# Two ada tiles and their gate moved into the first projections; the sample's kernel matrix assembled from DRAM to DRAM

## What was changed

The order of ada tiles, the first gate, and the way to w0.

Ada tiles 4 and 5 leave the place before the context's Y; the ada tiles are now multiplied after the projection steps 1, 3, 7, 11 and 15, with tiles 8 and 9 both after step 15. The first gate goes behind step 4, and its store and loads on SyncE behind those of `xj`. `W0R` is no longer stored: 16 copies take the same rows from `kern` to `w0` in DRAM, once the first gate has been evicted; `w0` has another layout, `[128, 2, 8, 4, 128]`. VectorE waits for the last Y product of the context instead of that store before it writes `vgT[0]`. The order in the ring, the points up to which GpSimd loads, and the steps at which it adds the bias to `xj` follow.

```diff
--- before.py
+++ after.py
@@ -25,6 +25,8 @@
            ("proj", 11): (7,), ("proj", 13): (8,), ("proj", 15): (9,), ("J", 0): (10,),
            **{("w1", max(3 * b - 27, b - 3)): (b,) for b in range(11, 31)}, ("w1", 64): (31,)}
 
+ADA_AT = ((4, 5), (6,), (7,), (8, 9))
+ADA_P = {1: (0,), 3: (1,), 7: (2,), 11: (3,), 15: (4, 5)}
 J_BEGIN = (list(range(8)), [0, 1, 2, 3, 8, 9, 10, 11])
 J_LAG = (0, 1)
 J_MOD = (7, 10)
@@ -76,7 +78,7 @@
         self.wz = tmp("wz", [8, 128, 2, 8, 128], BF16)
         self.wy = tmp("wy", [8, 128, 2, 8, 128], BF16)
         self.kern = tmp("kern", [8, 128, 2, 240], BF16)
-        self.w0 = tmp("w0", [128, 64, 128], BF16)
+        self.w0 = tmp("w0", [128, 2, 8, 4, 128], BF16)
         self.u = tmp("u", [2, 8, 128, 8, 128], BF16)
         self.v = tmp("v", [2, 8, 128, 8, 128], BF16)
         self.hs = tmp("hs", [128, 8, 1024], BF16)
@@ -126,14 +128,13 @@
     t = [(("ada", w), dr.w_ada[w], 4096) for w in range(4)]
     t += [(("ua", w), dr.w_ua[w], 4096) for w in range(2)]
     t += [((0, "ub"), dr.w_ub[0], 4096)]
-    t += [(("ada", w), dr.w_ada[w], 4096) for w in range(4, 6)]
     for hf in range(2):
         t += [((hf, "glu", w), dr.w_glu[w], 4096) for w in range(2)]
         for w in range(4):
             t += [((hf, "ga", w), dr.w_ga[w], 2048), ((hf, "pa", w), dr.w_pa[w], 2048),
                   ((hf, "gb", w), dr.w_gb[w], 2048), ((hf, "pb", w), dr.w_pb[w], 1024)]
             if hf == 0:
-                t += [(("ada", 6 + w), dr.w_ada[6 + w], 4096)]
+                t += [(("ada", a), dr.w_ada[a], 4096) for a in ADA_AT[w]]
         t += [((hf, "out", w), dr.w_out[w], 4096) for w in range(2)]
         if hf == 0:
             t += [((1, "ub"), dr.w_ub[0], 4096)]
@@ -243,24 +244,27 @@
     ua(1, 3, 6)
     pair("w0", 7)
     ua(1, 6, 8)
-    use("ada2", 0, 0, 2)
-    banks, turn = (0, 1, 2, 3, 4, 5, 6, 7), 0
+    banks, turn = (0, 1, 2, 3, 4, 5), 0
     for gb in range(8):
+        if gb == 4:
+            banks, turn = (0, 1, 2, 3, 4, 5, 6, 7), 0
         use("Y", 0, 2 * gb, 2 * gb + 2)
         use("ub", 0, gb, gb + 1)
     for gb in range(8):
         use("Z", 1, 4 * gb, 4 * gb + 4)
         pooling(0, gb, gb + 1)
     pooling(0, 8, 9)
-    use("gt", 0, 0, 1)
     use("fin", 0, 0, 2)
     for hf in range(2):
         use("glu", hf, 0, 16)
         for p in range(16):
             for j in (0, 2, 1, 3):
                 use("proj", hf, 4 * p + j, 4 * p + j + 1)
-            if hf == 0 and p % 4 == 3:
-                use("ada2", 0, 2 + p // 4, 3 + p // 4)
+            if hf == 0:
+                for k in ADA_P.get(p, ()):
+                    use("ada2", 0, k, k + 1)
+                if p == 4:
+                    use("gt", 0, 0, 1)
             if hf == 1 and 8 <= p < 12:
                 use("out", 1, 2 * (p - 8), 2 * (p - 8) + 2)
         use("out", hf, 8 * hf, 16)
@@ -523,7 +527,7 @@
                 e.wait_ge(*full_at("Y", hf, 2 * before + 1))
             sw, s = (s5w[0][gb % 4], s5w_in[gb % 4]) if hf == 0 else (s5w[1][0], s5w_in[0])
             if hf == 1:
-                ld(sw[:, 3], dr.w0[:, 8 * gb:8 * gb + 8, :], s)
+                ld(sw[:, 3].rearrange("p (s g) c -> p s g c", s=2), dr.w0[:, :, gb], s)
             ld(sw[:, 0:2], dr.wy[gb], s)
             ld(sw[:, 2], dr.u[hf, gb], s)
 
@@ -592,21 +596,13 @@
             store_v(0, gb)
         for gb in range(4, 8):
             load_z(gb)
-        e.wait_ge(w0_in, 1024)
-        ld(dr.w0, W0R[:], w0_out)
         e.wait_ge(*full_at("Y", 0, 15))
         ld(RS[:, 0], dr.st0, lam_bub_st_in)
-        e.wait_ge(*free_at("gt", 0, 0))
         gate_rows = dr.gates.rearrange("k v (j p) -> (k v j) p", p=128)
-        ld(gate_rows[0:32], grow[:], gates_out)
-        e.wait_ge(gates_out, 16)
 
         def load_gate(hf, kind, dst, s):
             ld(dst[:], dr.gates[kind, hf, :].partition_broadcast(128), s)
 
-        e.wait_ge(*full_at("Z", 1, 31))
-        load_gate(0, 0, gate1[0], g1_in)
-        load_gate(0, 1, gb1[0], gb1_in)
         e.wait_ge(*free_at("fin", 0, 1))
         for ri in range(2):
             for q in range(4):
@@ -623,7 +619,7 @@
         for hf in range(2):
             if hf == 1:
                 e.wait_ge(kept_s, 32)
-                e.wait_ge(w0_out, 16)
+                e.wait_ge(w0_out, 256)
                 for gb in range(8):
                     load_y(1, gb)
                     if gb:
@@ -650,6 +646,17 @@
                 for j in range(8):
                     ld(xj[hf][tb][16 * j:16 * j + 16, :], tile_rows(dr.xin, hf, tb, j), x_in[tb])
             if hf == 0:
+                e.wait_ge(*free_at("gt", 0, 0))
+                ld(gate_rows[0:32], grow[:], gates_out)
+                e.wait_ge(gates_out, 16)
+                load_gate(0, 1, gb1[0], gb1_in)
+                load_gate(0, 0, gate1[0], g1_in)
+                for i in range(2):
+                    e.wait_ge(k_out[i], 64)
+                for i in range(8):
+                    for s in range(2):
+                        ld(dr.w0[16 * i:16 * i + 16, s].rearrange("h b g c -> (b g) h c"),
+                           dr.kern.rearrange("b (g h) s c -> s (b g) h c", h=32)[s, :, 0:16, (7 - i) * 16:(7 - i) * 16 + 128], w0_out)
                 e.wait_ge(*full_at("proj", hf, 63))
                 ld(ln1[0][:], dr.ln1.partition_broadcast(128), ln1_in)
                 ld(hTr[0][:], dr.hs, hs_in)
@@ -771,14 +778,14 @@
                 e.dma_start(out=bandS[:].rearrange("p a b -> p (a b)"), in_=dr.c_bands).then_inc(identb_band_in, 16)
                 e.dma_start(out=wpool[:].rearrange("p a b -> p (a b)"), in_=dr.w_pool[0]).then_inc(identb_band_in, 16)
             if sub == 11:
-                load_to(9)
+                load_to(tile_no[0, "glu", 1] + 1)
         e.wait_ge(*free_at("A", 1, 15))
         for blk in range(8):
             gather(blk)
-        load_to(tile_no[0, "glu", 1] + 1)
+        load_to(tile_no[0, "pb", 0] + 1)
         for gb in range(8):
             load_v(gb)
-        load_to(tile_no["ada", 6] + 1)
+        load_to(tile_no["ada", 5] + 1)
 
         def add_bias(hf, xs, gb, second, g_sem, g_count, done, lo, hi):
             e.wait_ge(g_sem, g_count)
@@ -787,9 +794,9 @@
                 e.tensor_tensor(out=xs[hf][tb][:], in0=xs[hf][tb][:], in1=gb[hf][:], op=ALU.add).then_inc(done, 1)
 
         row = 0
-        for i in range(tile_no["ada", 6] + 1, tile_no[0, "w2", 7] + 1):
+        for i in range(tile_no["ada", 5] + 1, tile_no[0, "w2", 7] + 1):
             load_to(i + 1)
-            for key, steps in (((0, "pb", 2), (4, 5)), ((0, "pb", 3), (8, 9, 10, 11)), ((0, "out", 1), (13, 14))):
+            for key, steps in (((0, "pb", 3), (9, 10)), (("ada", 8), (11, 12)), ((0, "out", 0), (13, 14)), ((0, "out", 1), (15, 16))):
                 if i == tile_no[key]:
                     for step in steps:
                         e.wait_ge(mg_step, step)
@@ -1043,8 +1050,6 @@
         w0(7)
         for ct in range(6, 8):
             ua(1, ct)
-        ada2(0)
-        ada2(1)
         for gb in range(8):
             y(0, gb, gb + 1)
             ub(0, hT[0], gb, gb + 1)
@@ -1052,7 +1057,6 @@
             z(1, gb)
             pooling(0, gb, gb + 1)
         pooling(0, 8, 9)
-        gates(0)
         for ri in range(2):
             b = fill("fin", 0, ri)
             for q in range(4):
@@ -1102,8 +1106,11 @@
                     e.wait_ge(vg_made, 16 * hf + 16)
                 dense("proj", hf, 4 * p + 1, wpa, ms, vgT[hf], ts)
                 dense("proj", hf, 4 * p + 3, wpb, ms, (pbT[0], pbT2)[hf], ts, 4)
-                if hf == 0 and p % 4 == 3:
-                    ada2(2 + p // 4)
+                if hf == 0:
+                    for k in ADA_P.get(p, ()):
+                        ada2(k)
+                    if p == 4:
+                        gates(0)
                 if hf == 1 and 8 <= p < 12:
                     out(p - 8)
             for tb in range(4 * hf, 8):
@@ -1404,8 +1411,6 @@
                 z_out(1, j)
             pooling(0, gb, gb + 1)
         pooling(0, 8, 9)
-        e.wait_ge(*full_at("gt", 0, 0))
-        evicted(copy(grow[:], bank("gt", 0, 0)[0:32, 0:128]), "gt", 0, 0)
         e.wait_ge(*full_at("fin", 0, 1))
         for ri in range(2):
             b = got("fin", 0, ri)
@@ -1481,6 +1486,9 @@
                     e.wait_ge(*free_at("proj", hf, 4 * p - 1))
                 evicted(e.activation(out=sig[hf][1][:], in_=b[:], func=AF.Sigmoid, bias=binT[:, 20 + m:21 + m], scale=1.0), "proj", hf, 4 * p + 2)
                 keep(("proj", p))
+                if hf == 0 and p == 5:
+                    e.wait_ge(*full_at("gt", 0, 0))
+                    evicted(copy(grow[:], bank("gt", 0, 0)[0:32, 0:128]), "gt", 0, 0)
                 if hf == 1 and 9 <= p < 14:
                     j_step(p - 9)
             for s in range(5 * hf, begin[7] + lag + 4):
@@ -1804,7 +1809,7 @@
                 if it == at_:
                     last_affine(0, tb)
 
-        e.wait_ge(w0_out, 16)
```

(7 more changed lines are left out.)

## The computation

```python
mod = silu(c) @ w_ada + b_ada                       # shift, scale and gate, twice
h = layer_norm(x) * (1 + mod[:, 1]) + mod[:, 0]
z = h @ w_in + b_in                                 # u_a 1024, u_b 512, g_a 1024, g_b 1024
y_f, sf = s5(u_a, forward); y_b, sb = s5(u_a, backward)
v = gelu(y_f + y_b)
v = v * sigmoid(v @ w_glu + b_glu)
merged = sigmoid(g_a) * (v @ w_proj_a) + sigmoid(g_b) * (pool_mix(u_b) @ w_proj_b)
x = layer_norm(ALPHA * x + mod[:, 2] * (merged @ w_out + b_out), ln1_g, ln1_b)
h2 = layer_norm(x) * (1 + mod[:, 4]) + mod[:, 3]
f = square(relu(h2 @ w_mlp1 + b_mlp1)) @ w_mlp2 + b_mlp2
x = layer_norm(ALPHA * x + mod[:, 5] * f, ln2_g, ln2_b)
```

## Where the time went without the edit

| what | before |
|---|---|
| time, median of 3 runs | 1288.7 us (1261.31, 1288.7, 1374.15) |
| profiled execution, its own time | 1261.56 us |
| its span, slowest core | 1260.5 us |
| spans of the 8 cores | 1239.4 to 1260.5 us |
| granted TensorE clock of the cores | 0.916 to 0.935 |
| TensorE matmul busy | 1030.4 us (82%) |
| VectorE busy | 763.6 us (61%) |
| ScalarE busy | 505.2 us (40%) |
| GpSimd busy | 293.4 us (23%) |
| HBM read, written | 219.29 MB, 40.08 MB |

### Its profile

The page is one execution under the profiler, slowest core; times in us unless marked ns, Lnnn a source line. Parts: engine busy times, 40 slices in busy tenths (PEclk is TensorE's granted clock), DMA queues, the critical chain, the costliest instruction groups (busy, mean ns, idle before and its releaser), DMA issues.

```text
span 1260.5 us, 20881 instructions; the slowest of 8 cores (1239.4 to 1260.5 us)
## 1 busy us (share of the span) xinstructions
PE 1030.4 (82%) x6666; PEld 525.8 (42%) x6666; DVE 763.6 (61%) x1580; ACT 505.2 (40%) x725; POOL 293.4 (23%) x308
## 2 busy tenths in 40 slices
PE   0397259096889997679998979969999799999996
PEld 0364244065434443344443445424444345444443
DVE  7897589913377889867777110557338842361167
ACT  3376478424342221278882101125215474430000
POOL 2487368701002410000006000002063200033000
PEclk9999669589899999799998978989999998999999
DMA  9895657899977688567543785499946516634524
GB/s 210 186 251 157 126 114 195 186 250 265 167 153 147 108 153 195 125 149 137 119 90 91 166 178 147 82 239 230 180 116 122 113 67 152 133 69 115 100 51 84
DMA packets 90731, 186.53 MB, mean 148 GB/s; under 512 B 48320, under 2 KB 54272, under 8 KB 82176
## 3 DMA queue, kind: packets, MB, share of 16 engines
q0 software_dynamic: 15936, 78.42, 37.0%
q1 hardware_dynamic: 58400, 92.94, 26.7%
q10 hardware_dynamic: 16288, 13.83, 3.4%
HBM read 219.29 MB, written 40.08 MB: 206 GB/s over the span
## 4 chain that ended last, share of the span: by engine, by line
PE 46%; DVE 22%; DMA 12%; issue 9%; ACT 4%; POOL 4%; DVEq 1%; SPq 1%; ACTq 0%; POOLq 0%
PE psum L859 22%; PE psum L1156 10%; PE psum L1145 5%; DVE T1S L1779 4%; DMA RS<-st 3%; DVE T1S L1776 3%; POOL W0R L749 2%; DMA vT<-v 2%; DVE RS L1783 2%; PE psum L853 2%; DVE T2S L1777 2%; DMA Cm<-cmat 2%; DMA s5wS<-u 2%; PE psum L953 2%; PE psum L944 2%
## 5 line engine op out<-in xcount | busy, mean ns | idle before, releaser
L859 PE MATMUL psum<-h2T,wring 128*128 128x512 bf16 x1024 | 224.2, 382 | 6.0 <-ACT h2T L1194 6.0
L1156 PE MATMUL psum<-wring,hid 128*128 128x512 bf16 x768 | 174.4, 390 | 7.0 <-ACT hid L1419 4.7
L859 PEld LDWEIGHTS psum<-h2T,wring 128*128 128x128 bf16 x1024 | 100.5, 98 | 128.9 <-issue 10.4
L1918 DVE TENSOR_TENSOR rl<-psum,gate 128x512 f32<-128x512 f32 x32 | 22.1, 691 | 159.7 <-PE psum L1156 147.0
L1156 PEld LDWEIGHTS psum<-wring,hid 128*128 128x128 bf16 x768 | 76.1, 100 | 102.4 <-issue 17.4
L1432 ACT ACTIVATE rl<-psum,bias 128x512 f32<-128x512 f32 x128 | 87.2, 683 | 68.7 <-PE psum L859 63.2
L714 POOL DMA_DIRECT2D wring<-w x32 | 17.1, 535 | 360.6 <-PE psum L859 235.6
L859 PE MATMUL psum<-hTP,wring 128*128 128x512 bf16 x384 | 88.3, 384 | 1.7 <-ACT ZS L1176 1.4
L1900 DVE TENSOR_TENSOR hid<-rl 128x512 bf16<-128x512 f32 x48 | 41.8, 882 | 58.9 <-ACT rl L1432 58.9
L1072 PE MATMUL psum<-vT,wring 128*128 128x512 bf16 x256 | 57.0, 386 | 12.4 <-DMA vT<-v 12.4
L1779 DVE TENSOR_TENSOR T1S<-T1S,T2S 128x128 f32<-128x128 f32 x128 | 58.2, 454 | 13.4
(11 more groups left out here) (231 smaller groups left out, 1968.1 us busy)
## 6 DMA issues: line engine op xcount, KB each, us to landing
wring<-w POOLq DMA_DIRECT2D x32, 1024.0 KB, 11.3
wring<-w_ada POOLq DMA_DIRECT2D x12, 1024.0 KB, 16.6
xsl<-xin SPq DMA_DIRECT2D x16, 512.0 KB, 10.5
xj<-xin SPq DMA_DIRECT2D x128, 64.0 KB, 2.4
x1s<-xj SPq DMA_DIRECT2D x16, 512.0 KB, 5.2
xf<-x1s SPq DMA_DIRECT2D x16, 512.0 KB, 10.6
yout<-xf SPq DMA_DIRECT2D x124, 64.0 KB, 15.7
wy<-WYb ACTq DMA_DIRECT2D x16, 256.0 KB, 3.7
```

Of the source, the lines that this page charges most:

```text
L859: t = e.matmul(b[:], lhsT=wv[:, k, cols], rhs=rhs[:, k, ts], start=(k == 0), stop=(k == nk - 1))
L1156: t = e.matmul(b[:], lhsT=hid[:, 8 * ks + k, tb * 128:(tb + 1) * 128], rhs=wv[:, k, :], start=(ks == 0 and k == 0), stop=(ks == 3 and k == 7))
```

## Forecast, written ahead of the run

The prediction took the kernel as bound by transfers until about 330 us, and the LayerNorm stage by VectorE. It summed -18 + 5 + 7 = -6 us, from 1261 to 1255 us, range 1239 to 1273 us.

## Timing with the edit

Run time went up by 0.7%.

| | before | changed |
|---|---|---|
| undisturbed runs, us | 1259.5, 1261.31 | 1268.87, 1269.95, 1270.61 |
| ratio to before, 95% interval | | 1.007 [1.0043, 1.0098] |
| profiled execution, its own time / span | 1261.56 / 1260.5 us | 1268.87 / 1267.7 us |
| spans of the cores | 1239.4 to 1260.5 us | 1252.2 to 1267.7 us |
| matmul busy / VectorE busy | 1030.4 / 763.6 us | 1031.8 / 762.3 us |

The medians, 1275.01 us before and 1270.28 us changed, mix in disturbed executions and order the two kernels the other way; the ratio leaves those out. The forecast was 1255 us (1239 to 1273): the time lies in the range, but on the wrong side of no change.

What follows compares the result with a forecast made beforehand.

Steps and rivals of the forecast that it cites:

- About 18 us earlier at the start of the projections: Up to the projections: most of 9.5 us idle, 4.7 us at vgT and some 4 us low clock and Z waits come back.
- The gb 1 and pb 1 tiles come late, 5 us: In the projections: both tiles wait for ga 0's last use, are wanted some 10 us later, stall about 5 us.
- The second w_out tile starts the LayerNorm stage 7 us late, and nothing absorbs it: End of projections: tile waits for pa 3's last use; 19.4 us load, some 10 us work left; VectorE-bound stage about 7 us late.
- the way to 1290 us: Projections: copy and two ada tiles crowd the weight queue, groups 8 us late, clock falls; slower by over 2% had 0.08.

## Looking back

### Why the prediction was wrong: the gain was half the size, and GpSimd's adds were not in the sum

**The main cause.** The change is 0.7% slower (1.007 [1.0043, 1.0098], 1268.87 to 1270.61 us against 1259.5 and 1261.31 us) because its new order of ring tiles and of GpSimd's adds makes the end of the first projections late. The second w_out tile lands in a ring place that pa 3 gives free only with its last product; it was issued at 457.13 us and landed 13.79 us later, and TensorE stood for 10.4 us. With the order alone, and the old store, the kernel was still slower (1.0043 [1.0016, 1.0070]) and the wait still 9.8 us. From the last vgT product to the first h2T product the kernel lost 11.4 us (85.4 before, 96.8 changed; means of seven cores, as the eighth was held up by another load in one of the runs). With only that wait taken away (both halves of the output projection multiplied with the first w_out tile) the stretch took 91.0 us, and with the adds put early again as well 85.6: the wait cost 5.8 us and the adds 5.4. That last kernel took 1.0008 [0.9965, 1.0051] of the time before; its interval and that of the change still touch, so the shares rest on the traces.

**The sum against what was measured.** The forecast was 18 us gained at the start of the projections, 5 lost for gb 1 and pb 1, and 7 lost for w_out: 6 us faster. Measured, as means of the cores: 9.1 us gained, 4.0 lost in the projections, 11.5 lost up to the first h2T product, 1.1 behind it, so 7.5 us slower.

**"About 18 us earlier at the start of the projections."** The direction was right, the size was half: 9.1 us, 4.8 at the first GLU product and 4.3 at vgT. The step that failed took the idle time and the waits of the sample's Z stage for the store's doing. SyncE issued the store behind all Z loads (at 303.0 us, the last of them at 301.8 on core 1), so it could delay only the last of them by sharing the engines. The wait for s5wP<-u is still there, 9.2 us against 12.7 in the mean of the eight cores, and from 310 to 330 us TensorE is still idle for 5.0 us of 20, against 8.6. What did come back there didn't need the store gone: with the new order and the old store the idle time was 4.8 us, with the old order and no store 7.9. The two parts of the change also free the same time: the order alone, store kept, brought the projections to 352.4 us; the copy alone, order kept, to 356.3; both together to 352.9, against 362.0.

**"The gb 1 and pb 1 tiles come late, 5 us."** The wait came, a little smaller: 3.6 us on core 0, 2.8 us as the mean of the eight cores (2.0 to 3.9).

**"The second w_out tile starts the LayerNorm stage 7 us late, and nothing absorbs it."** The mechanism was right; the stage grew from 54.9 to 60.9 us, and 5.8 us came back with the wait gone. The 7 us doesn't follow from the two numbers given for it, 19.4 us of load against 10 us of work left, which make 9.4. Both were too large: the load took 13.8 us, and with a wait of 10.4 us only 3.4 us of work were left behind the last product with pa 3.

**What the sum didn't have.** First, GpSimd's adds of the bias to xj. The diff shows their steps go from 4, 5, 8 to 11, 13 and 14 to 9 to 16, and the prediction passed over it, which put 5.4 us at nothing. Each add takes 2.35 us, and a VectorE scan step that meets one takes 2.2 to 2.9 us in place of 0.29. Before, the last add ended 5.7 us ahead of the start of the last vgT product; changed, it ended 9.1 us behind it, and the last mgT started 5.8 us behind the last vgT product and not 2.2. The Trainium skill, SBUF — State Buffer, "Who interferes with whom", says that a VectorE instruction with two inputs in SBUF contends with a GpSimd instruction that reads SBUF, over a port pair that it calls an exclusive lock. The trace agrees: the 0.29 us grow by about the length of one add, and every scan step of over 1 us, 64 before and 56 changed over the eight cores, overlaps an add. Second, two more ada tiles on TensorE in this stretch, of 0.8 us and more each, one of them between the last projection and the first output product. Taking them out of their old place saved nothing, since TensorE stood waiting for W0R there (27.6 us before, 30.3 changed, core 0).

**"Copy and ada tiles crowd the weight queue, every later group comes 8 us late" (the way to 1290 us).** It did not happen: TensorE waited for one group, for 3.6 us. The DMA share did rise to 1.00 from 440 to 460 us (0.72 before), and the reserve was small: with the same 2 MB in one transfer of long rows pb cost 9.3 us and the kernel 1.0125. On one core of the run in which nothing waited for w_out the last copies landed at 492.4 us, and VectorE waited 7.2 us for the LayerNorm's load, issued beside them.

**What stays open.** Order and copy together are behind order alone by 1.4 us at the first h2T product and 5.8 us at the end, though the intervals of the two kernels overlap. From the first to the last product with hid, where w0 is read, the five kernels measured with its new layout took 151.8 to 153.9 us, and the three with the old layout 149.8 to 151.5 us; a load of w0 took 5.0 to 5.9 us against 4.6 to 5.1 (medians over eight cores). That points to the layout, whose pieces are 1 KB and no longer 2 KB. But single cores of one execution lie between 146.6 and 154.8 us in this stage, and the kernel that wrote the copy in the old layout was held up 36.6 us by another wait, so this is argued and not shown.

### What to carry to other kernels

When tiles move in a ring, write out for every tile behind them which tile gives its place free, and when: the tiles that were taken out here cost nothing in their old place, the one that slid into its neighbour's place made TensorE wait 10.4 us. Two waits that end at the same edge can't be added up: each part of the change alone gave 5.7 and 9.6 us at the start of the projections, both together 9.1. Side work of GpSimd belongs where VectorE has slack, and a move of it by a step or two is part of a change's price. A mean over cores can hide one that was held up by something else: look at the cores one by one before it is read.

### What the runs showed of the hardware

- 2 MB from DRAM to DRAM in 128 transfers of 16 KB, 256 bytes in a piece, went at some 27 GB/s with a DMA share of 0.1. SyncE's issues set that pace: each took it 0.56 us and the next began 0.61 us after the last, and 16 KB in 0.61 us are 27 GB/s. With 16 transfers of 128 KB of the same pieces the issues took a median of 1.55 us each (core 0, weights beside them), the landing 14.3 us.
- A VectorE operation with two inputs in SBUF that meets a GpSimd add of 2.35 us took 2.2 to 2.9 us and not 0.29 (64 of 64 such steps before, over eight cores; none of the 234 short ones met an add).
- One transfer of 2 MB in 16 KB rows disturbed the weight loads more than 8192 pieces of 256 bytes: 1.0125 against 1.007. The Trainium skill, DMA: Bandwidth & Descriptors, "Specifications", puts the least size for full rate at 512 bytes. No run here compares the rates of the two undisturbed, and the small pieces were also spread over 60 us and the rows over 22, so which of the two matters is open.
